# Expert loops of a two-layer diffusion trunk: the loading queue issues the next step's first gate and up matrices before the current step's down matrices

## The chip, the cores and the metric

The kernel runs on one core of one Trainium2 chip. The metric is the device time of one execution in microseconds (us); of the kernel before there are three timed runs, whose median counts, and one more execution that was profiled. TensorE does the matrix products, VectorE, ScalarE and GpSimd the elementwise work, and SyncE (SP) issues nearly all loads of weights from HBM. A load is issued by SP, travels through 16 DMA engines, and is reported by a semaphore when it has landed in the core's on-chip memory.

## The reference, cut to what matters

Two groups of 128 tokens (context and latent) pass through two layers. In each layer a mixer (attention in layer 0, convolution and recurrence in layer 1) is followed by a mixture of experts, and the change lies in that last part alone:

```python
scores = jax.nn.sigmoid((xt @ w_router).astype(jnp.float32))
_, idx = lax.top_k(scores + router_bias.astype(jnp.float32), TOP_K)     # 8 of 64 experts for a token
...
def expert_block(args):
    xb, e = args
    hb = jax.nn.silu(xb @ w_gate[e]) * (xb @ w_up[e])
    return hb @ w_down[e]
...
shared = (jax.nn.silu(xt @ ws_gate) * (xt @ ws_up)) @ ws_down
```

An expert has three float32 matrices of 1024 x 256, 1024 x 256 and 256 x 1024 elements, 1 MiB each. With 256 tokens and 8 experts for each, all 64 experts of a layer are used, so each layer reads 192 MiB of routed weights and 3 MiB of shared ones.

## The kernel before, in words

Every weight of an expert is read once. The experts are ranked by their number of tokens, and `STEPS` packs them into 28 steps per layer, each of 128 rows on TensorE: a step of kind T holds two experts of up to 64 tokens, M three (64, 32 and 32 tokens), D one (128) and Q four (32 each). The sequence is `TMMTTTTTMTTTTMTTTTMDMMTTMTDQ`, so there are 8 steps of kind M in a layer and 16 in all. The routed experts are numbered n = 1 to 64 in the order of the steps; n = 0 is the shared expert. In this text G(n) is the pair of loads of expert n's gate and up matrix (2 MiB, `load_gate_up`, line 508) and D(n) the load of its down matrix (1 MiB, `load_down`, line 511).

Step p on TensorE (function `step` under `experts`) is: `gate_up(p)` (line 1135: the gate and up products), the first half of the gathering of step p+1 (line 1123), the combining of step p-1 (line 1167), a transposition, the second half of the gathering, and `down(p)` (line 1158). The end of `gate_up(p)` counts up the semaphore `gu_done`, the two halves of `down(p)` count up `y_filled`. `gate_up(p)` waits for the G loads of all experts of its step, `down(p)` for their D loads.

The weights stand in two rings of U = 4 places. G(n) goes to place n % 4 of one ring and may be issued once `gate_up` of the step that held expert n-4 is done; D(n) goes to place n % 4 of the other, and may be issued once `down` of that step is done. `OWNER[n]` is the step of expert n. Both are issued by SP, which carries out its instructions strictly in the order of the program: while it waits for a semaphore, everything written behind that wait waits too. The program reads the number of an expert out of on-chip memory (`value_load`, on SP a TENSOR_LOAD and two register instructions) before it issues that expert's loads.

Before the change, SP does this for each step s from 1 on (lines 535 to 556): it reads the numbers of all experts of the step, issues the G loads of the step in order, each behind its own wait for `gu_done`, and then the D loads of the step, each behind its own wait for `y_filled`. Then comes the next step. The first loads (experts 0 to 3) stand ahead of this loop, or have no wait.

Two examples of the waits, worked out from `STEPS` and `OWNER`. Step 1 (M) holds experts 3, 4 and 5; step 2 (M) holds 6, 7 and 8; step 3 (T) holds 9 and 10. G(6) waits for `gate_up(0)`, G(7), G(8) and G(9) for `gate_up(1)`, D(5) for `down(0)`, D(7) to D(9) for `down(1)`, D(10) for `down(2)`. Step 8 (M) holds 19, 20 and 21, step 9 (T) 22 and 23: G(21) and G(22) wait for `gate_up(7)`, G(23) for `gate_up(8)`, D(21) for `down(7)`, D(23) for `down(8)`.

Of the kernel before, what the change touches and what calls it, by code (L numbers as in the profile page):

```python
# [25 lines left out]
NE, FE = 64, 256  # L26
# [12 lines left out]
U = 4  # L39
# [8 lines left out]
def plan():  # L48

    column = {"T": STATIC + DOUBLE, "D": STATIC, "M": M0, "Q": NE - 4 * QUADS}  # L50
    steps, n = [], 1
    for i, kind in enumerate(SEQUENCE):
        m = len(WIDTHS[kind])
        steps += [(kind, column[kind] if i else 0, m, n)]
        column[kind] += m if i else 0
        n += m
    return steps


def rank_of(c):  # L60

    i, k = (c - M0) // 3, (c - M0) % 3
    return c if not M0 <= c < M0 + 3 * MIXED else M0 + i if k == 0 else M0 + MIXED + 2 * i + k - 1
# [10 lines left out]
STEPS = plan()  # L74
NS = len(STEPS)
OWNER = [None] + [s for s, (_, _, m, _) in enumerate(STEPS) for _ in range(m)]
# [70 lines left out]
def trunk_kernel(nc, A, out, place):  # L147
# [68 lines left out]
    with ctx:  # L216
# [3 lines left out]
        def sem(name):  # L220
            return ctx.enter_context(nc.semaphore(name))

        ncst = max(b for _, b in place.values())
        cst = sb("cst", [P, ncst])
        lmask = sb("lmask", [P, 8 * P], U8)
# [98 lines left out]
        eint = wk[:, 12160:12224].bitcast(I32)  # L324
# [35 lines left out]
        gu_in = [[sem(f"gu_in{l}_{k}") for k in range(U)] for l in range(2)]  # L360
        d_in = [[sem(f"d_in{l}_{k}") for k in range(U)] for l in range(2)]
# [10 lines left out]
        sh_g, sh_gu, sh_sg, sh_h, sh_y = (sem(f"sh_{k}") for k in ("g", "gu", "sg", "h", "y"))  # L372
# [5 lines left out]
        gu_done, sg_ready, hid_step, h_ready = sem("gu_done"), sem("sg_ready"), sem("hid_step"), sem("h_ready")  # L378
        t_done, hsT_ready, sl_ready = sem("t_done"), sem("hsT_ready"), sem("sl_ready")
        y_filled = sem("y_filled")  # L380
# [47 lines left out]
        def slot(n):  # L428
            if SLOT[n] == 3:
                return slot3[:, :, 0:order[n].shape[2]]  # L430
            return wring[:, SLOT[n], :].rearrange("p (c n) -> p c n", c=KC)[:, :, 0:order[n].shape[2]]
# [30 lines left out]
        def drained(eng, j):  # L462
            eng.wait_ge(ev_done, j + 1)
# [17 lines left out]
        @block.sync  # L481
        def _(sp):
            sp.dma_start(cvec[:, 0, :], A["c_ctx"].rearrange("(p c) -> p c", c=KC)).then_inc(cvec_in, 16)
            sp.dma_start(cvec[:, 1, :], A["c"].rearrange("a (p c) -> (a p) c", c=KC)).then_inc(cvec_in, 16)

            def load_tiles(a, b, early=()):
                for n in range(a, b):
                    if BEFORE[n] is not None and BEFORE[n] not in early:
                        sp.wait_ge(mm_done, tile_job[BEFORE[n]] + 1)
                    if n == 4:  # L490
                        sp.wait_ge(wt_in[2], 16)
                    if n == 3:
                        sp.dma_start(slot(n)[:, 0:4, :], order[n][:, 0:4, :]).then_inc(ada3_in, 16)
                        sp.dma_start(slot(n)[:, 4:8, :], order[n][:, 4:8, :]).then_inc(wt_in[SLOT[n]], 16)
                    else:
                        sp.dma_start(slot(n), order[n]).then_inc(wt_in[SLOT[n]], 16)
                    if n == 0:
                        sp.dma_start(cst[:, 0:early_cst], A["cst"][:, 0:early_cst]).then_inc(cst0_in, 16)
                        sp.dma_start(x[:, 0, :], A["x_prompt"][0]).then_inc(x_in, 16)
                        sp.dma_start(x[:, 1, :], A["x_sample"][0]).then_inc(x_in, 16)  # L500
                    if n == 4:
                        sp.dma_start(cst[:, early_cst:mid_cst], A["cst"][:, early_cst:mid_cst]).then_inc(cst_in, 16)
                    if n == 9:
                        sp.dma_start(cst[:, mid_cst:], A["cst"][:, mid_cst:]).then_inc(cst2_in, 16)

            def load_gate_up(k, wg, wu, s):
                for i, w in enumerate((wg, wu)):
                    sp.dma_start(gu_slot[k][:, i], w.rearrange("(p c) f -> p c f", c=KC)).then_inc(s, 16)  # L508

            def load_down(k, wd, s):  # L510
                sp.dma_start(d_slot[k], wd.rearrange("(p c) n -> p c n", c=2)).then_inc(s, 16)

            def of(w, l, e):
                return A[w][l, bass.ds(e, 1)].rearrange("a k n -> (a k) n") if not isinstance(e, int) else A[w][l, e]

            for l in range(2):
                load_tiles(T["in", 1, 3] if l else 0, T["out", l, 1] + 1)
                if l == 0:
                    drained(sp, AJ["v", NU - 1])
                else:  # L520
                    sp.wait_ge(o_ready, 2)
                sp.wait_ge(kv_out, 64)
                sp.wait_ge(mm_done, max(tile_job[n] for n in range(T["out", l, 0]) if SLOT[n] == FREE[l]) + 1)
                ring = RING[l]
                load_gate_up(ring[0], A["ws_gate"][l], A["ws_up"][l], gu_in[l][0])
                load_down(0, A["ws_down"][l], d_in[l][0])
                load_gate_up(ring[1], of("w_gate", l, 0), of("w_up", l, 0), gu_in[l][1])
                load_down(1, of("w_down", l, 0), d_in[l][1])
                sp.wait_ge(mm_done, tile_job[T["out", l, 0]] + 1)
                load_gate_up(ring[2], of("w_gate", l, 1), of("w_up", l, 1), gu_in[l][2])  # L530
                sp.wait_ge(xa_ready, 3 * (l + 1))
                load_down(2, of("w_down", l, 1), d_in[l][2])
                sp.wait_ge(mm_done, tile_job[T["out", l, 1]] + 1)
                sp.wait_ge(id_ready, l + 1)
                for s, (kind, c0, m, n0) in enumerate(STEPS):
                    if s == 0:
                        continue
                    ids = [sp.value_load(eint[0:1, r:r + 1], min_val=0, max_val=NE - 1) for r in map(rank_of, range(c0, c0 + m))]
                    for q in range(m):
                        n = n0 + q  # L540
                        if n == U:
                            sp.wait_ge(sh_gu, l + 1)
                        elif n > U:
                            sp.wait_ge(gu_done, l * NS + OWNER[n - U] + 1)
                        load_gate_up(ring[n % U], of("w_gate", l, ids[q]), of("w_up", l, ids[q]), gu_in[l][n % U])
                        if n < U:
                            load_down(n, of("w_down", l, ids[q]), d_in[l][n])
                    for q in range(m):
                        n = n0 + q
                        if n < U:  # L550
                            continue
                        if n == U:
                            sp.wait_ge(sh_y, l + 1)
                        elif n > U:
                            sp.wait_ge(y_filled, 2 * (l * NS + OWNER[n - U] + 1))
                        load_down(n % U, of("w_down", l, ids[q]), d_in[l][n % U])
                sp.wait_ge(flag_ready, l + 1)
                ov = OV[l]
                with sp.If(sp.value_load(flagi[0:1, 0:1], min_val=0, max_val=1) > 0):
                    sp.wait_ge(gu_done, (l + 1) * NS)  # L560
                    sp.wait_ge(y_filled, 2 * (l + 1) * NS)
                    with sp.Fori(0, NE) as e:
                        sp.wait_ge(ov["y"], 4 * e)
                        load_gate_up(0, of("w_gate", l, e), of("w_up", l, e), ov["in"])
                        load_down(0, of("w_down", l, e), ov["in"])
                    sp.wait_ge(ov["y"], 4 * NE)
                if l == 0:

                    sp.wait_ge(gu_done, (l + 1) * NS)
                    load_tiles(T["in", 1, 0], T["in", 1, 3], early=range(T["in", 1, 0]))  # L570
                    sp.wait_ge(x_ready, 4)
            sp.wait_ge(xn_ready, 9)
            sp.dma_start(out["y_prompt"][0], fin[:, 0, :]).then_inc(y_out, 16)
            sp.wait_ge(xn_ready, 10)
            sp.dma_start(out["y_sample"][0], fin[:, 1, :]).then_inc(y_out, 16)
# [1615 lines left out]
```

## Time and profile before

| | |
|---|---|
| timed runs | 1529.01, 1532.91, 1534.88 us; median 1532.91 us |
| profiled execution | 1529.24 us, of which 1527.1 us are the span between its first and last instruction |
| TensorE busy | 1394.5 us (91% of the span) |
| VectorE, ScalarE, GpSimd busy | 587.7, 330.9 and 106.0 us |
| loads issued by SP and other hardware queues | 498.03 MB |
| mean rate of all loads | 337 GB/s over the span |

The expert loop of layer 0 runs from about 263 to 752 us of the span, that of layer 1 from about 1020 to 1504 us: together nearly two thirds of it. A row of the profile names the line, the engine and the operation, then output<-input; PE is TensorE, SPq is SP's queue of instructions. In brackets stands for how long the engine was idle just before the row, and what ended the idle time.

### The profile page before, as it was taken

The page shows a single profiled execution, that of the slowest core. Times are in us where ns is not written, and L with a number is a line of the kernel's source. Part 1 is how long each engine was busy: PE and PEld are TensorE (multiplying, and loading weights), DVE is VectorE, ACT ScalarE, POOL GpSimd, SP SyncE. Part 2 cuts the span into 40 slices and gives each one's busy share as a digit, 9 for nine tenths or more (in the row PEclk, how much of TensorE's full clock was granted, in tenths as well). Part 3 has the DMA queues.
Part 4 walks back from the last instruction along what each step waited for, and adds up shares of the span by engine and source line. Part 5 has one row for each costly group of instructions (what it writes and reads, how often), then busy time and mean ns, then how long its engine had stood idle before and what let it go on. Part 6 is the DMA issues. An engine that isn't in the chain of part 4 may idle for free.

```text
span 1527.1 us, 22444 instructions
## 1 busy us (share of the span) xinstructions
PE 1394.5 (91%) x9065; PEld 687.7 (45%) x9065; DVE 587.7 (38%) x1300; ACT 330.9 (22%) x626; POOL 106.0 (7%) x158
## 2 busy tenths in 40 slices
PE   4899898899999999889899988898999999998994
PEld 1345557344444454344444445473444444443441
DVE  1125625333333333333446255353334333333333
ACT  1101422111222122121310324221112112211222
POOL 3400000000000000000221053100000000000002
PEclk9999989999999999999999999999999999999997
DMA  9997754799999999999985445748999999999992
GB/s 329 363 339 250 249 219 162 296 381 419 414 394 418 408 417 419 401 399 399 393 290 186 149 165 179 280 170 348 389 419 412 411 419 407 419 390 417 419 418 122
DMA packets 106248, 514.54 MB, mean 337 GB/s; under 512 B 9577, under 2 KB 10772, under 8 KB 56096
## 3 DMA queue, kind: packets, MB, share of 16 engines
q1 hardware_dynamic: 100112, 498.03, 82.5%
q0 software_dynamic: 6032, 15.06, 3.0%
q8 instruction: 74, 1.21, 0.3%
q14 instruction: 30, 0.25, 0.0%
HBM read 507.68 MB, written 2.24 MB: 334 GB/s over the span
## 4 chain that ended last, share of the span: by engine, by line
PE 68%; DMA 20%; DVE 5%; ACT 3%; issue 2%; SPq 2%; POOL 0%; DVEq 0%; ACTq 0%
PE bank L1135 25%; DMA big<-in_w_up_dram 16%; PE bank L747 11%; PE bank L1158 8%; PE bank L1123 6%; PE bank L1167 5%; PE bank L735 4%; DMA big<-in_w_in_attn_dram 2%; PE bank L762 2%; PE bank L1076 1%; DMA big<-in_w_ada_dram 1%; SPq L508 1%; PE bank L715 1%; PE bank L1085 1%; ACT big L1369 1%
## 5 line engine op out<-in xcount | busy, mean ns | idle before, releaser
L1135 PE MATMUL bank<-big 128*32 128x512 f32 (+2 forms) x2304 | 408.2, 615 | 49.1 <-DMA big<-in_w_up_dram 47.4
L1135 PEld LDWEIGHTS bank<-big 128*32 128x32 f32 (+2 forms) x2304 | 137.6, 128 | 314.3 <-issue 314.3
L1158 PE MATMUL bank<-big 128*32 128x512 f32 (+1 forms) x1152 | 204.4, 597 | 0.0
L747 PE MATMUL bank<-big,hT 128*128 128x512 f32 (+1 forms) x416 | 177.1, 586 | 7.7 <-DMA big<-in_w_in_attn_dram 4.8
L1123 PEld LDWEIGHTS bank<-onehot,big 128*128 128x128 bf16 x2688 | 151.2, 98 | 43.6 <-issue 43.3
L1123 PE MATMUL bank<-onehot,big 128*128 128x128 bf16 x2688 | 168.4, 219 | 0.0
L1440 ACT ACTIVATE big<-bank,sl 128x512 bf16<-128x512 f32 x108 | 74.2, 687 | 359.9 <-PE bank L1158 359.9
L1167 PE MATMUL bank<-big,back 128*128 128x512 bf16 x648 | 149.0, 379 | 0.0
L1884 DVE TENSOR_TENSOR big<-big,bank 128x256 f32<-128x256 f32 x56 | 23.6, 421 | 316.2 <-ACT big L1432 316.2
L1910 DVE SCALAR_TENSOR_TENSOR xn<-bank,sl,big 128x512 f32<-128x512 f32 x108 | 81.1, 751 | 128.1 <-ACT big L1440 128.1
L747 PEld LDWEIGHTS bank<-big,hT 128*128 128x128 f32 x416 | 79.7, 193 | 103.6 <-issue 97.0
L1158 PEld LDWEIGHTS bank<-big 128*32 128x32 f32 (+1 forms) x1152 | 58.7, 124 | 102.3 <-issue 97.1
L1432 ACT ACTIVATE big<-bank 128x256 f32<-128x256 f32 x56 | 21.5, 383 | 339.4 <-PE bank L1135 339.4
L1167 PEld LDWEIGHTS bank<-big,back 128*128 128x128 bf16 x648 | 60.9, 98 | 64.9 <-issue 1.7
L1892 DVE COPY big<-bank 128x256 f32<-128x256 f32 x56 | 23.8, 425 | 160.4 <-PE bank L1146 160.4
L641 POOL TENSOR_TENSOR x<-x,xn 128x512 f32<-128x512 f32 x8 | 9.9, 1259 | 1080.7 <-DVE xn L1954 1080.7
L1915 DVE TENSOR_TENSOR big<-xn,big 128x512 bf16<-128x512 f32 x108 | 74.2, 687 | 5.3
L1444 ACT ACTIVATE big<-xn 128x512 bf16<-128x512 f32 x108 | 67.5, 625 | 16.2 <-DVE xn L1910 16.2
L762 PE MATMUL bank<-big,cT 128*32 128x512 f32 x384 | 51.1, 667 | 18.8 <-DMA big<-in_w_ada_dram 18.8
L735 PE MATMUL bank<-big,hT 128*128 128x512 f32 x128 | 56.0, 596 | 0.0
L1428 ACT ACTIVATE big<-bank 128x512 f32<-128x512 f32 x56 | 33.4, 597 | 71.5 <-PE bank L1123 71.5
L1879 DVE COPY big<-bank 128x512 f32<-128x512 f32 x56 | 38.7, 692 | 7.5 <-PE bank L1123 5.9
(314 smaller groups left out, 1071.7 us busy)
## 6 DMA issues: line engine op xcount, KB each, us to landing
big<-in_w_gate_dram SPq DMA_DIRECT2D x128, 1024.0 KB, 11.7
big<-in_w_up_dram SPq DMA_DIRECT2D x128, 1024.0 KB, 13.8
big<-in_w_down_dram SPq DMA_DIRECT2D x128, 1024.0 KB, 13.8
big<-in_w_ada_dram SPq DMA_DIRECT2D x23, 2048.0 KB, 12.2
big<-in_w_in_rec_dram SPq DMA_DIRECT2D x8, 2048.0 KB, 11.3
big<-in_w_in_attn_dram SPq DMA_DIRECT2D x4, 2048.0 KB, 16.8
big<-in_w_out_attn_dram SPq DMA_DIRECT2D x2, 2048.0 KB, 11.2
big<-in_w_out_rec_dram SPq DMA_DIRECT2D x2, 2048.0 KB, 11.7
```

Of the source, the lines that this page charges most:

```text
L735: mm = pe.matmul(bk[:, :], hT[:, c, g * P:(g + 1) * P], slot(T["out", l, half])[:, c, :], start=(c == 0), stop=(c == KC - 1))
L747: mm = pe.matmul(bk[:, 0:w.shape[2]], hT[:, c, g * P:(g + 1) * P], w[:, c, :], start=(c == 0), stop=(c == KC - 1))
L762: mm = pe.matmul(bk[ROWS * q:ROWS * (q + 1), :], cT[:, c, :], w[:, c, :], start=(c < NT), stop=(c >= KC - NT))
L1123: mm = pe.matmul(bk[:, i * P:(i + 1) * P], xb[:, n // 3, n % 3, c, :], onehot[:, b, n // 3, :], start=(n == 0), stop=(n == 5))
L1135: mm = pe.matmul(gub[r, :], hg[:, b, c, r], gu_slot[RING[l][(n0 + q) % U]][:, :, c, :], start=(c == 0), stop=(c == KC - 1))
L1158: mm = pe.matmul(yb[half][r, :], hsT[:, f, r], d_slot[(n0 + q) % U][:, f, half * 512:(half + 1) * 512], start=(f == 0), stop=(f == 1))
L1167: pe.matmul(acc[2 * g + half][:, :], back[:, g * P:(g + 1) * P], ysp[:, a, half * 512:(half + 1) * 512], start=False, stop=False)
L1440: act.activation(ysp[:, 0, half * 512:(half + 1) * 512], yb[half][:, :], ACT.Copy, scale=sl[:, 1:2]).then_inc(y1_ready, 1)
L1444: act.activation(ysp[:, 1, half * 512:(half + 1) * 512], rem[:, half * 512:(half + 1) * 512], ACT.Copy).then_inc(y2_ready, 1)
L1879: dve.tensor_copy(hg[:, b, 4:8, :], gub[:, :].rearrange("p (c t) -> p c t", c=4)).then_inc(hgb_ev, 1)
L1910: dve.scalar_tensor_tensor(out=rem[:, h], in0=yb[half][:, :], scalar=sl[:, 1:2], in1=ysp[:, 0, h], op0=ALU.mult, op1=ALU.subtract).then_in ...
L1915: ins = dve.tensor_tensor(ysp[:, 2, h], rem[:, h], ysp[:, 1, h], ALU.subtract)
```

## The change

The loop on SP is written anew with two helpers. `next_gate_up` reads the number of one expert, waits for its place in the ring and issues its G loads; `next_down` does the wait and the load of one D. In step s, SP now issues the G loads of the step that are still missing, then the first G of step s+1, and only then the D loads of step s. Nothing is added or removed: the same loads with the same waits, in another order. Only the first G of a step moves, and with it the reading of its expert's number. The reading of the other numbers moves too, each to just ahead of its own G.

```diff
+                ids = {}
+
+                def next_gate_up(n, c):
+                    ids[n] = sp.value_load(eint[0:1, rank_of(c):rank_of(c) + 1], min_val=0, max_val=NE - 1)
+                    if n == U:
+                        sp.wait_ge(sh_gu, l + 1)
+                    elif n > U:
+                        sp.wait_ge(gu_done, l * NS + OWNER[n - U] + 1)
+                    load_gate_up(ring[n % U], of("w_gate", l, ids[n]), of("w_up", l, ids[n]), gu_in[l][n % U])
+
+                def next_down(n):
+                    if n == U:
+                        sp.wait_ge(sh_y, l + 1)
+                    elif n > U:
+                        sp.wait_ge(y_filled, 2 * (l * NS + OWNER[n - U] + 1))
+                    load_down(n % U, of("w_down", l, ids[n]), d_in[l][n % U])
+
                 for s, (kind, c0, m, n0) in enumerate(STEPS):
                     if s == 0:
                         continue
-                    ids = [sp.value_load(eint[0:1, r:r + 1], min_val=0, max_val=NE - 1) for r in map(rank_of, range(c0, c0 + m))]
                     for q in range(m):
-                        n = n0 + q
-                        if n == U:
-                            sp.wait_ge(sh_gu, l + 1)
-                        elif n > U:
-                            sp.wait_ge(gu_done, l * NS + OWNER[n - U] + 1)
-                        load_gate_up(ring[n % U], of("w_gate", l, ids[q]), of("w_up", l, ids[q]), gu_in[l][n % U])
-                        if n < U:
-                            load_down(n, of("w_down", l, ids[q]), d_in[l][n])
+                        if n0 + q not in ids:
+                            next_gate_up(n0 + q, c0 + q)
+                        if n0 + q < U:
+                            next_down(n0 + q)
+                    if s + 1 < NS:
+                        next_gate_up(STEPS[s + 1][3], STEPS[s + 1][1])
                     for q in range(m):
-                        n = n0 + q
-                        if n < U:
-                            continue
-                        if n == U:
-                            sp.wait_ge(sh_y, l + 1)
-                        elif n > U:
-                            sp.wait_ge(y_filled, 2 * (l * NS + OWNER[n - U] + 1))
-                        load_down(n % U, of("w_down", l, ids[q]), d_in[l][n % U])
+                        if n0 + q >= U:
+                            next_down(n0 + q)
```

On SP, at the end of step 1 of layer 0, the rows before are these: G(5) with its wait, D(4) and D(5), the numbers of step 2's three experts (one of three readings is shown), and then G(6) with its wait.

```order
L508 ISA [waits gu_done]
L508 DMA big<-in_w_gate_dram 128x2048
L508 DMA big<-in_w_up_dram 128x2048
L511 DMA big<-in_w_down_dram 128x2048 [waits sh_y]
L511 DMA big<-in_w_down_dram 128x2048 [waits y_filled]
L538 TENSOR_LOAD big
L538 ISA x2
...
L508 ISA [waits gu_done]
L508 DMA big<-in_w_gate_dram 128x2048
L508 DMA big<-in_w_up_dram 128x2048
```

In the changed kernel, at the same place, G(6) follows G(5), and D(4) and D(5) come behind it.

```order
L508 ISA [waits gu_done]
L508 DMA big<-in_w_gate_dram 128x2048
L508 DMA big<-in_w_up_dram 128x2048
L538 TENSOR_LOAD big
L538 ISA x2
L508 ISA [waits gu_done]
L508 DMA big<-in_w_gate_dram 128x2048
L508 DMA big<-in_w_up_dram 128x2048
L511 DMA big<-in_w_down_dram 128x2048 [waits sh_y]
L511 DMA big<-in_w_down_dram 128x2048 [waits y_filled]
```

What moved there is G(6) with its number, past the two D loads and their waits.

On SP in step 8, of kind M, the rows before are G(21), the three D loads of experts 19 to 21, the numbers of step 9, and G(22).

```order
L508 ISA [waits gu_done]
L508 DMA big<-in_w_gate_dram 128x2048
L508 DMA big<-in_w_up_dram 128x2048
L511 DMA big<-in_w_down_dram 128x2048 [waits y_filled] x3
L538 TENSOR_LOAD big
L538 ISA x2
...
L508 ISA [waits gu_done]
L508 DMA big<-in_w_gate_dram 128x2048
L508 DMA big<-in_w_up_dram 128x2048
```

In the changed kernel G(22) stands ahead of the three D loads.

```order
L508 ISA [waits gu_done]
L508 DMA big<-in_w_gate_dram 128x2048
L508 DMA big<-in_w_up_dram 128x2048
L538 TENSOR_LOAD big
L538 ISA x2
L508 ISA [waits gu_done]
L508 DMA big<-in_w_gate_dram 128x2048
L508 DMA big<-in_w_up_dram 128x2048
L511 DMA big<-in_w_down_dram 128x2048 [waits y_filled] x3
```

What moved is G(22), past three D loads of which the last waits for a later event than G(22) does. The instructions of the other engines keep their order.

## Rows read from the trace of the kernel before

**Rows 1.** The page: its heading, gate-up and down products, issues of down loads

```profile
span 1527.1 us, 22444 instructions
...
L1135 PE MATMUL bank<-big 128*32 128x512 f32 (+2 forms) x2304 | 408.2, 615 | 49.1 <-DMA big<-in_w_up_dram 47.4
...
L1158 PE MATMUL bank<-big 128*32 128x512 f32 (+1 forms) x1152 | 204.4, 597 | 0.0
...
big<-in_w_down_dram SPq DMA_DIRECT2D x128, 1024.0 KB, 13.8
```

**Rows 2.** Waits of SP's queue: us in total, times, longest

```profile
SPq L511 <- PE bank L1158: 294.3, 42, 7.7
```

**Rows 3.** Windows in layer 0: stretch, length, busy time by engine, clock, DMA share, GB/s

```profile
253.00:293.00 40.00, 39.17 (x287) 22.17 (x287) 15.16 (x36) 5.47 (x11) 0.00 (x0) 1.00 0.73 282
293.00:313.00 20.00, 14.68 (x113) 5.55 (x115) 5.47 (x12) 2.93 (x5) 0.00 (x0) 0.83 1.01 415
313.00:333.00 20.00, 19.63 (x168) 9.04 (x161) 6.63 (x15) 3.88 (x7) 0.00 (x0) 1.00 0.91 341
333.00:413.00 80.00, 77.09 (x556) 36.41 (x557) 30.85 (x66) 17.12 (x29) 0.00 (x0) 1.00 1.01 419
413.00:433.00 20.00, 18.84 (x158) 8.68 (x152) 6.49 (x14) 3.50 (x6) 0.00 (x0) 1.00 0.93 364
643.00:653.00 10.00, 10.00 (x84) 4.30 (x83) 5.46 (x12) 2.52 (x4) 0.00 (x0) 1.00 0.90 360
703.00:723.00 20.00, 20.00 (x131) 8.90 (x124) 8.77 (x17) 5.49 (x10) 0.00 (x0) 1.00 0.96 388
```

**Rows 4.** Windows in layer 1, the same columns

```profile
1079.00:1099.00 20.00, 18.16 (x128) 8.32 (x122) 8.46 (x17) 5.72 (x10) 0.00 (x0) 1.00 0.94 368
1369.00:1389.00 20.00, 16.53 (x168) 7.44 (x164) 6.49 (x14) 3.50 (x6) 0.00 (x0) 1.00 0.89 362
```

**Rows 5.** Timeline of layer 0, steps 1 and 2: start, length, SP's issues, one gate-up

```profile
270.92 0.33 SPq L508 DMA_DIRECT2D big<-in_w_gate_dram  x1
...
279.16 5.54 SPq L511 DMA_DIRECT2D big<-in_w_down_dram  x2
286.99 0.34 SPq L508 DMA_DIRECT2D big<-in_w_gate_dram  x1
...
291.53 0.33 SPq L508 DMA_DIRECT2D big<-in_w_gate_dram  x1
...
305.86 9.88 PE L1135 MATMUL bank<-big 128*32 128x512 f32 x64 [5.32 <-DMA big<-in_w_up_dram]
```

**Rows 6.** Timeline of layer 1: first issue for steps 2 and 21, and their gate-ups

```profile
1047.88 0.33 SPq L508 DMA_DIRECT2D big<-in_w_gate_dram  x1
...
1062.16 8.91 PE L1135 MATMUL bank<-big 128*32 128x512 f32 x64 [5.27 <-DMA big<-in_w_up_dram]
...
1372.93 0.33 SPq L508 DMA_DIRECT2D big<-in_w_gate_dram  x1
...
1385.41 7.07 PE L1135 MATMUL bank<-big 128*32 128x512 f32 x64 [3.47 <-DMA big<-in_w_up_dram]
```

**Rows 7.** Timeline of SP, layer 0: pairs of down loads in steps 3, 9, 22, 25

```profile
316.84 8.51 SPq L511 DMA_DIRECT2D big<-in_w_down_dram  x2
...
417.33 8.52 SPq L511 DMA_DIRECT2D big<-in_w_down_dram  x2
...
641.19 8.51 SPq L511 DMA_DIRECT2D big<-in_w_down_dram  x2
...
695.92 8.52 SPq L511 DMA_DIRECT2D big<-in_w_down_dram  x2
```

**Rows 8.** Timeline of TensorE, layer 0: gate-ups of steps 7 and 8, down of step 8

```profile
391.11 7.04 PE L1135 MATMUL bank<-big 128*64 128x512 f32 x32
...
409.16 7.07 PE L1135 MATMUL bank<-big 128*32 128x512 f32 x64 [1.78 <-DMA big<-in_w_up_dram]
...
421.81 3.64 PE L1158 MATMUL bank<-big 128*32 128x512 f32 x32
```

## The prediction

> **What bounds the kernel now.** I read the page first. TensorE is the busy engine, and its costliest group, the gate-up products, stood idle for 49.1 us, of which 47.4 us were ended by the landing of an up matrix [rows 1]. The reader is to see that the down products beside them have no idle time ahead of them at all. So the question is why up matrices land late.
>
> The windows answer it [rows 3]. From 333 to 413 us the 16 DMA engines are busy 1.01 of the time, which is what a full stretch shows, and move 419 GB/s. A load of 1 MiB (1.0486 MB) then takes 1.0486 MB / 419 GB/s = 2.50 us. A step of two experts has six such loads, 15.0 us, and one of three experts nine, 22.5 us. On TensorE a step takes 16.27 us: gate-up of step 7 starts at 391.11, and step 8 could have started at 409.16 - 1.78 = 407.38 [rows 8]. So in the steps of three experts (M) the loads set the pace, in those of two (T) TensorE does by a little, and the loads use the T steps to catch up. Summed over a layer the loads win: 64 x 7.5 = 480 us against 28 x 16.27 = 456 us. While the DMA engines are full, no order of the same loads makes the loop faster. What an order can give is time in which they are not full.
>
> Those times are the other windows: shares of 0.73 to 0.96 [rows 3], and 0.94 and 0.89 [rows 4]. The lost time of a stretch is (1.01 - share) x length: 11.2, 2.0, 1.6, 1.1 and 1.0 us in layer 0; 1.4 and 2.4 us in layer 1. The last view is SP's queue: ahead of D loads it waits 294.3 us for down products, 42 times [rows 2]. Most of that is harmless, because loads issued earlier are still moving. It matters where the queue of loads runs dry.
>
> **The start of a layer.** G(5) is issued at 270.92. G(6) could be issued then too, since it waits for gate_up(0) as G(5) does, but it stands behind D(4) and D(5), which wait for the shared experts' down and for down(0), and goes out at 286.99 [rows 5]. The change issues it some 15 us earlier, into idle DMA engines. That is not worth 15 us, because the next loads, G(7) and G(8), wait for gate_up(1) in either order and go out from 291.53 on. What changes is that they find the DMA engines empty, not busy with G(6). A batch of two G on empty engines is in the trace at step 21 of layer 1: first issue at 1372.93, gate-up at 1385.41, 12.48 us [rows 6]. So gate_up(2) would start at 291.53 + 12.48 = 304.01 where it started at 305.86: **1.85 us**. In layer 1 the issue is at 1047.88, so 1060.36 for 1062.16: **1.80 us** [rows 6]. Upper bound: the whole wait of 5.32 and 5.27 us [rows 5, 6]; lower bound 0. I take the worked values, since the nearest row is of the same kind of batch.
>
> **Pairs of downs that block a G.** In steps 3, 9, 22 and 25 of layer 0 a pair of down loads takes SP 8.51 to 8.52 us [rows 7]: the second one waits for the down product of the step before, and the G behind it, whose place has been free since the gate-up before that, waits with it. After the change this G stands ahead of the pair, so the DMA engines have two more loads (5.0 us) to do during those 8.5 us. The windows show a loss at each of these places: **2.0** (313 to 333), **1.6** (413 to 433), **1.1** (643 to 653) and **1.0 us** (703 to 723) [rows 3]; in layer 1 the one at step 3 is plain, **1.4 us** (1079 to 1099) [rows 4]. All are smaller than 5.0 us, so I count them as closed. Bounds: 0 for each if the loss is made by something else, and the figure itself. The 2.4 us from 1369 to 1389 stay: G(49) at 1372.93 is issued when gate_up(20) ends, and no down stands ahead of it.
>
> **What the moved loads are paid with.** D loads go out later. In a T step the D loads now wait for the gate-up of the step before, at about 391.11 - 9.2 = 381.9 us for a down product at 391.11 + 12.65 = 403.8 (gate-up to down is 421.81 - 409.16 = 12.65 [rows 8]). That leaves 21.9 us. A down load lands 13.8 us after its issue at the median [rows 1], and two more loads ahead of it make 18.8. Covered, by 3 us. In an M step cover is thin: after the up load that starts its gate-up, the queue now holds one G and three D, 5 x 2.50 = 12.5 us, and the product needs the last D after 12.65 us. The trace before cannot show such a wait, since there the three D came after 7.5 us. Where it appears, the next G, which has already landed, waits less, so most of it is taken back. I take 0.1 us for each of the 16 M steps, **1.6 us**; the bounds are 0 and 1.25 us each, half a load.
>
> The readings of expert numbers cost nothing: after D(5) is out (279.16 + 5.54 = 284.70), three readings take until 286.99, so at most 0.76 us for one [rows 5], and the one that now stands between two G lies beside the 5.0 us that the first of them moves. If the DMA engines are empty there, it costs at most 0.76 us once per layer.
>
> **The sum.** 1.85 + 1.80 + 2.0 + 1.6 + 1.1 + 1.0 + 1.4 = 10.75 us, less 1.6, is **9.15 us**. The profiled execution took 1529.24 us (span 1527.1 [rows 1], 2.1 us around it), so 1520.1 us. That execution lies 3.7 us below the median of the timed runs, 1532.91, so on their scale I forecast 1532.91 - 9.15, about **1523.7 us**. Half a per cent, 7.7 us, is about what a measurement of this kernel can tell from no change: the three runs alone differ by 5.9 us.
>
> A rule speaks against the change. The Trainium skill, page "DMA: Bandwidth & Descriptors", section "Bandwidth", puts the limit of loads from HBM at about 358 GB/s for a core (when its neighbour streams too). By that, as an estimate, a load takes 2.93 us and the 186 loads of experts 3 to 64 take 545 us, more than the 490 us of 253 to 743 us; there would be no gap to close, and the sum would shrink to the start terms (1530.9 us, the first rival's time). The trace disagrees, with its 419 GB/s [rows 3].
>
> **The rivals.**
>
> *The gaps only move* (no change). The places in the rings are freed by TensorE alone, and a G that is issued early brings forward the moment at which SP has nothing it may issue. The 2.4 us at 1369 us, which no order removes, speak for it [rows 4]; against it speaks that at each place of [rows 7] a G was free to go. Then only the start terms stay: 3.65 - 1.6 = 2.05 us, so 1530.9 us.
>
> *Late downs* (slower). In the M steps the third D lands after its product is ready, and the waits are not taken back because the next step's loads are late by as much. At half a load each, 16 x 1.25 = 20 us, against 10.75 gained: 9.25 us slower, 1542.2 us. It decides from 10.75 / 16 = 0.67 us per M step on. For it speaks the cover of 0.15 us; against it, that the gate-up behind an M step is itself behind these same loads, so that one wait replaces another.
>
> *The clock comes back too* (faster still). Behind the two long waits the gate-ups took 9.88 and 8.91 us [rows 5, 6], where the others take 7.07 [rows 8]; the granted clock from 293 to 313 us was 0.83 of full [rows 3], a mixture of 2.4 and 1.2 GHz. If waits of some 3.5 us no longer do this, as in step 21 of layer 1 (3.47 us, and 7.07 us behind it [rows 6]), 2.81 + 1.84 = 4.65 us more come back, and if the downs cost nothing: 10.75 + 4.65 = 15.4 us, 1517.5 us. The Trainium skill, "TensorE: Matmul & The Clock Gate", "Part 1: The HAM clock gate", says that an idle TensorE falls to 1.2 from 2.4 GHz; the rows agree only in part, since that 3.47 us wait cost nothing.
>
> **How the numbers follow.** Chances: forecast 0.50, gaps only move 0.28, clock too 0.15, late downs 0.07. The range reaches from the clock case less the 3 us by which runs lie apart from their median, 1514, to the case of the moved gaps plus 3 us, 1534; it leaves out late downs and little else. Of the forecast's own 0.50 I put 0.36 above 7.7 us, since its two least certain terms (1.1 and 1.0) just decide that. So faster 0.36 + 0.15 = 0.51, same 0.14 + 0.28 = 0.42, slower 0.07.
>
> **What would show it.** Right: G(6) issued at about 272 us, gate_up(2) near 304; DMA shares of 1.0 where [rows 3] has 0.90 to 0.96; a sum of waits for up matrices below 47.4 us by some 9. Wrong: a wait of the down products (line 1158) for in_w_down in the M steps; or shares that dip as before, at other times. The forecast fails if the lost time is not made by SP's order but by the DMA engines themselves, or if a wait of TensorE that is removed in one step comes back in the next.

## The result, and the profile after

The changed kernel took 1512.95 us (median of 4 runs, 1512.51 to 1513.58), beside 1530.96 us for the kernel before (4 runs, 1527.58 to 1534.88): a ratio of 0.9882, 95% interval [0.9863, 0.9900]. That is 18.0 us faster, about twice the 9.15 us that was forecast, and just below the range. The profiled execution took 1513.58 us, 15.7 us less than the profiled one of before.

The page of the changed kernel (its lines from 1135 on lie 8 further down, so 1143 is gate-up and 1166 the down product) shows the same three groups as [rows 1]:

```profile
span 1511.8 us, 22444 instructions
...
L1143 PE MATMUL bank<-big 128*32 128x512 f32 (+2 forms) x2304 | 406.4, 614 | 34.1 <-DMA big<-in_w_up_dram 32.3
...
L1166 PE MATMUL bank<-big 128*32 128x512 f32 (+1 forms) x1152 | 204.4, 597 | 1.3 <-DMA big<-in_w_down_dram 1.3
...
big<-in_w_down_dram SPq DMA_DIRECT2D x128, 1024.0 KB, 14.2
```

These three rows explain the span. Waits for up matrices fell by 47.4 - 32.3 = 15.1 us, gate-up's own busy time by 408.2 - 406.4 = 1.8 us, and the down products now wait 1.3 us: 15.1 + 1.8 - 1.3 = 15.6, and the span fell by 15.3 us.

SP's queue waits nearly as long as before in total, but ahead of other loads. Its waits of before, of which [rows 2] holds one, had this beside it:

```profile
SPq L508 <- PE bank L1135: 385.8, 53, 15.1
```

In the changed kernel the two are:

```profile
SPq L508 <- PE bank L1143: 524.3, 54, 13.3
SPq L511 <- PE bank L1166: 145.0, 26, 6.7
```

The sum is 669.3 us, where it was 680.1 us. What SP waits for has changed sides: it now stands mostly ahead of a G, and half as long ahead of a D.

The start of layer 0 is nearly as foretold (1.85 us were forecast). In the timeline G(6) leaves at 273.75, ahead of D(4) and D(5), and gate_up(2) starts 1.4 us sooner behind G(5) than in [rows 5] (305.29 - 271.74 = 33.55 us, where it was 305.86 - 270.92 = 34.94):

```profile
271.74 0.34 SPq L508 DMA_DIRECT2D big<-in_w_gate_dram  x1
...
273.75 0.35 SPq L508 DMA_DIRECT2D big<-in_w_gate_dram  x1
...
279.96 5.54 SPq L511 DMA_DIRECT2D big<-in_w_down_dram  x2
...
305.29 8.77 PE L1143 MATMUL bank<-big 128*32 128x512 f32 x64 [3.94 <-DMA big<-in_w_up_dram]
```

These windows lie at about the same steps as [rows 3] (start of the layer, then steps 3, 9, 22 and 25 of layer 0) and [rows 4]; by the end the steps come some 16 us sooner:

```profile
253.80:293.80 40.00, 39.17 (x287) 22.17 (x287) 15.16 (x36) 5.48 (x11) 0.00 (x0) 1.00 0.76 292
293.80:313.80 20.00, 16.06 (x135) 6.39 (x133) 5.46 (x12) 2.93 (x5) 0.00 (x0) 0.91 1.00 414
...
313.80:333.80 20.00, 19.64 (x165) 9.95 (x162) 7.53 (x16) 4.49 (x8) 0.00 (x0) 1.00 1.01 419
413.80:433.80 20.00, 18.60 (x152) 9.25 (x150) 6.94 (x17) 3.50 (x6) 0.00 (x0) 1.00 1.01 418
633.00:653.00 20.00, 20.00 (x172) 9.41 (x165) 7.52 (x16) 4.49 (x8) 0.00 (x0) 1.00 0.97 393
703.00:723.00 20.00, 20.00 (x132) 10.70 (x130) 7.22 (x15) 4.29 (x8) 0.00 (x0) 1.00 1.01 418
1069.30:1089.30 20.00, 20.00 (x136) 8.72 (x130) 8.63 (x17) 5.34 (x9) 0.00 (x0) 1.00 1.01 420
1355.00:1375.00 20.00, 15.91 (x148) 7.09 (x140) 6.49 (x14) 3.50 (x6) 0.00 (x0) 0.91 0.98 396
```

The window of step 22 is 20 us long here and was 10 us in [rows 3]. As step 22 now starts 6 us sooner, it answers to this stretch of the kernel before:

```profile
639.00:659.00 20.00, 20.00 (x171) 9.48 (x164) 7.51 (x16) 4.48 (x8) 0.00 (x0) 1.00 0.91 358
```

The reader is to look at the last column too, not only at the share before it. From 313 to 333 us the rate was 341 GB/s before and is 419 now. Over the whole part of each loop in which the loads set the pace, the same view gives this, before:

```profile
293.00:743.00 450.00, 425.07 (x3211) 197.49 (x3213) 161.50 (x347) 90.48 (x155) 0.00 (x0) 0.98 1.00 407
1049.00:1489.00 440.00, 418.05 (x3163) 196.18 (x3159) 159.72 (x345) 88.86 (x153) 0.00 (x0) 0.98 1.00 411
```

and after:

```profile
293.80:733.00 439.20, 423.11 (x3207) 195.91 (x3209) 161.56 (x347) 90.53 (x155) 0.00 (x0) 0.98 1.01 416
1039.00:1475.00 436.00, 419.17 (x3183) 195.93 (x3184) 160.87 (x347) 90.23 (x155) 0.00 (x0) 0.99 1.01 416
```

Time lost against 419 GB/s was 450 x (1 - 407/419) + 440 x (1 - 411/419) = 12.9 + 8.4 = 21.3 us, and is 439.2 x 3/419 + 436 x 3/419 = 6.3 us. The difference, 15.0 us, is about the whole change of the span, 15.3. (One GB/s in the rounding of a row is 1.1 us of each loop.) The Trainium skill, "DMA: Bandwidth & Descriptors", section "Bandwidth", gives about 358 GB/s for each core when both cores of a pair stream at once. This kernel runs on one core, and its trace shows 416 GB/s over 439 us, so that the rule which the prediction held against the change is for another case than this one.

### The profile page after: what moved, and what is told of

It reads as the page before. It is cut to its first block, busy times and chain, and to the rows that moved or that the text cites. A ratio compares the mean times of both kernels' runs of the same rounds, so it can differ in the third digit from the quotient of the medians.

```text
span 1511.8 us, 22444 instructions
## 1 busy us (share of the span) xinstructions
PE 1391.0 (92%) x9065; PEld 685.0 (45%) x9065; DVE 587.7 (39%) x1300; ACT 331.2 (22%) x626; POOL 106.2 (7%) x158
## 4 chain that ended last, share of the span: by engine, by line
PE 73%; DMA 15%; DVE 5%; ACT 3%; SPq 2%; issue 1%; POOL 0%; DVEq 0%; ACTq 0%
PE bank L1143 26%; PE bank L755 11%; DMA big<-in_w_up_dram 11%; PE bank L1166 9%; PE bank L1131 7%; PE bank L1175 6%; PE bank L743 4%; DMA big<-in_w_in_attn_dram 2%; PE bank L1084 1%; DMA big<-in_w_ada_dram 1%; PE bank L770 1%; PE bank L1093 1%; PE bank L723 1%; DMA big<-in_w_down_dram 1%; ACT big L1377 1%
## 5 line engine op out<-in xcount | busy, mean ns | idle before, releaser
L1143 PE MATMUL bank<-big 128*32 128x512 f32 (+2 forms) x2304 | 406.4, 614 | 34.1 <-DMA big<-in_w_up_dram 32.3
## 6 DMA issues: line engine op xcount, KB each, us to landing
big<-in_w_in_rec_dram SPq DMA_DIRECT2D x8, 2048.0 KB, 11.8
big<-in_w_out_rec_dram SPq DMA_DIRECT2D x2, 2048.0 KB, 11.7
```

The lines of the kernel that those rows point to most:

```text
L1143: mm = pe.matmul(gub[r, :], hg[:, b, c, r], gu_slot[RING[l][(n0 + q) % U]][:, :, c, :], start=(c == 0), stop=(c == KC - 1))
```

## The experiments

**Theory A**: the gain is made where a pair of D loads blocked a G that was free to go, behind M steps and at the start of a layer, and the sum left out places or made them too small. **Rival B**: the gain is spread over all steps, because SP now runs ahead everywhere. Beside them stand the rivals of the prediction. Each kernel is the changed one but for the lines shown. Gains are worked out as (1 - ratio) x the median of the kernel before on the same chip (1532.06 to 1533.18 us); the intervals are some 2 to 3 us to each side, so that a difference of two gains of less than about 3 us can't be told from nothing by the timed runs alone.

**The reading of numbers alone** (`reads`). No G is moved; only the reading of each number stands just ahead of its own G.

```diff
-                    if s + 1 < NS:
+                    if s + 1 < NS and s in ():
```

> No G moves past a D in this one: SP keeps the order of the kernel before, and only the reading of each expert's number is moved from the head of its step to just ahead of that expert's own G. Theory A (the gain comes from G loads that no longer stand behind a D whose wait ends later): no change, within 3 us of the kernel before. Rival C (the gain comes from SP reading fewer numbers between a D and the next G): 5 to 10 us faster.

Measured: 1529.45 us (12 runs), ratio 0.9981 [0.9968, 0.9995], 2.9 us faster. The reading was not free. The window from 313 to 333 us shows where it acted, 367 GB/s where [rows 3] has 341:

```profile
313.00:333.00 20.00, 19.95 (x169) 8.50 (x164) 6.49 (x14) 3.50 (x6) 0.00 (x0) 1.00 0.93 367
```

So two or three readings (at most 0.76 us each) between the last D and the next G are part of the same gap. Not all that is gained there lasts in this trace: gate_up(8) of layer 0 starts 2.1 us sooner after gate_up(3) than before, but gate_up(27) of layer 1 starts 1.7 us later after gate_up(0), because waits came back in between.

**The start of a layer alone** (`first`): `s == 1`.

> The first G of the next step goes ahead of the D loads in step 1 alone (G(6) ahead of D(4) and D(5)), in both layers. Theory A: gate_up(2) starts 1.4 to 1.9 us earlier in each layer, 3 to 4 us faster in all, and up to 3 us more where its slow clock does not come. Rival B (every step with a G moved ahead has its share, because the queue of loads is longer everywhere): 1 us or less.

Measured: 1527.24 us (12 runs), 0.9968 [0.9955, 0.9980], 4.9 us faster, 2.0 more than the reading alone, which the intervals don't tell from nothing.

**Behind the M steps** (`behind_m`): steps 3, 9, 14, 22 and 25 of both layers, where the pair of D loads of a T step stands behind the last D loads of an M step.

```diff
+                    if s + 1 < NS and s in (3, 9, 14, 22, 25):
```

> The first G of the next step goes ahead of the D loads only in the steps of two experts that follow one of three (steps 3, 9, 14, 22 and 25). Theory A: the windows in which the DMA engines were not full close here, 10 to 14 us faster of the 18 us of the whole change. Rival B: 5 of 26 steps have some 4 us of it. Rival D (late downs): not tested here, the down products of steps of three experts have the same loads ahead of them as before.

Measured: 1518.54 us (6 runs), 0.9914 [0.9897, 0.9930], 13.2 us faster, 10.3 more than the reading alone. Ten of the 52 moves make most of the gain.

**The changed kernel again** (`whole`), beside those three.

> The changed kernel once more, on the same chip as the parts beside it: 15 to 19 us faster than the kernel before, both theories. Its runs lie within about 1 us of each other where those of the kernel before lie several us apart.

Measured: 1513.79 us (5 runs), 0.9880 [0.9862, 0.9898], 18.4 us faster.

**The M steps alone** (`m_steps`): `s in (2, 8, 13, 18, 20, 21, 24)`, where the moved G stands ahead of three D, the only steps in which the prediction saw thin cover for the downs.

> The first G of the next step goes ahead of the D loads only in steps of three experts (2, 8, 13, 18, 20, 21 and 24). Theory A: the DMA engines were full there already, so no gain, 0 to 3 us; the third D lands later, down products may wait by 1 to 2 us in all, as the profile of the whole change shows (1.3 us). Rival B: 5 us faster or more. Rival D (late downs cost what the other steps gain): 3 us slower or more.

Measured: 1529.88 us (12 runs), 0.9974 [0.9961, 0.9988], 4.0 us faster, 1.1 more than the reading alone, which the intervals don't tell from nothing. No down product waits:

```profile
L1166 PE MATMUL bank<-big 128*32 128x512 f32 (+1 forms) x1152 | 204.4, 597 | 0.0
```

This takes the ground from "late downs".

**All other steps** (`others`): `s in (4, 5, 6, 7, 10, 11, 12, 15, 16, 17, 19, 23, 26)`.

> The first G of the next step goes ahead of the D loads only where neither the step nor the one before it holds three experts, or the step holds one (4 to 7, 10 to 12, 15 to 17, 19, 23 and 26). Theory A: the DMA engines are full and no G is held up, no change, within 3 us. Rival B: 13 of 26 steps have half of the gain, 8 us or more.

Measured: 1529.50 us (12 runs), 0.9979 [0.9964, 0.9994], 3.2 us faster, 0.3 more than the reading alone. Rival B falls: half of the moves do nothing that can be measured. The reading and the four parts beyond it make 2.9 + 2.0 + 10.3 + 1.1 + 0.3 = 16.6 us, and the whole change 18.4, the same within the intervals.

**No neighbouring M steps** (`apart`). The whole change, and the steps in an order without two M in a row.

```diff
-SEQUENCE = "TMMTTTTTMTTTTMTTTTMDMMTTMTDQ"
+SEQUENCE = "TMTMTTTTMTTTTMTTTTMDMTMTMTDQ"
```

> The changed kernel with the sequence of steps written so that no two steps of three experts follow each other (TMTMTTTTMTTTTMTTTTMDMTMTMTDQ), the same number of each kind. Theory A: what is left after the change is the wait of gate_up in the second of two neighbouring steps of three experts (3.9, 4.8, 3.5 and 4.1 us, and 1.7 to 2.9 us of slow clock behind each), where two G wait for the gate-up before them; these go, and some of their lost time comes back elsewhere because the loads are the bound: 5 to 15 us faster than the whole change. If the loads are the bound everywhere already, no change from it.

Measured: 1512.73 us (5 runs), 0.9875 [0.9854, 0.9897], 19.2 us faster: the same as the changed kernel, and not the 5 to 15 us better that Theory A expected first. The wait that stood ahead of step 2 stands ahead of step 3, the M step that now comes later:

```profile
299.80 7.09 PE L1143 MATMUL bank<-big 128*64 128x512 f32 x32
319.66 8.77 PE L1143 MATMUL bank<-big 128*32 128x512 f32 x64 [3.54 <-DMA big<-in_w_up_dram]
```

This one other order of the steps, which spreads the heavy ones, gains nothing. That fits the prediction's view that the waits that are left belong to the amount of loads (480 us against 456 us of products).

**The seven places of the sum** (`named`). Exactly the moves that the prediction gave a term, for what that sum is worth.

```diff
-                    if s + 1 < NS:
+                    if s + 1 < NS and s in ((1, 3, 9, 22, 25), (1, 3))[l]:
```

> The first G of the next step is moved only at the seven places that the prediction's sum counts: behind steps 1, 3, 9, 22 and 25 of layer 0 and behind steps 1 and 3 of layer 1. The numbers are read just ahead of each G, as in all of these kernels (reading alone gave 2.9 us, the seven moves should add their own). Theory A (the places were right, and the sum was short because other places of the same kind were left out): the seven terms give about what was forecast, 9 to 11 us beyond the 2.9 us, so 12 to 14 us below the kernel before. Rival B (the terms themselves are too large, the loops' gaps are spread over every step behind an M step in both layers): 4 to 7 us beyond the reading, 7 to 10 us below the kernel before.

Measured: 1517.41 us (5 runs), 0.9904 [0.9884, 0.9924], 14.7 us faster, 11.8 more than the reading alone, and above both expectations. At step 3 of layer 0, the rate from 313 to 333 us is 415 GB/s:

```profile
313.00:333.00 20.00, 20.00 (x173) 9.41 (x166) 7.51 (x16) 4.48 (x8) 0.00 (x0) 1.00 1.01 415
```

What that place is worth is read from the start of gate_up(3) to that of gate_up(8). In the kernel before the first one starts at

```profile
325.33 7.09 PE L1135 MATMUL bank<-big 128*64 128x512 f32 x32 [0.37 <-DMA big<-in_w_up_dram]
```

and the second at 409.16 [rows 8], 83.83 us later; with the seven moves they start at

```profile
323.67 7.09 PE L1143 MATMUL bank<-big 128*64 128x512 f32 x32
...
404.30 7.07 PE L1143 MATMUL bank<-big 128*32 128x512 f32 x64
```

which is 80.63 us: 3.2 us at a place that had a term of 2.0. The reading alone gave 2.1 us of it in its trace.

**The places that were left out** (`missed`): step 14 of layer 0, and steps 9, 14, 22 and 25 of layer 1.

```diff
-                    if s + 1 < NS:
+                    if s + 1 < NS and s in ((14,), (9, 14, 22, 25))[l]:
```

> The move is made only at the five places of the same kind that the prediction's sum left out: behind step 14 of layer 0 and behind steps 9, 14, 22 and 25 of layer 1. Theory A: they hold what was missing of the measured gain, 4 to 6 us beyond the 2.9 us of the reading, so 7 to 9 us below the kernel before. Rival B': these places were rightly left out and the gain there is below 1.5 us beyond the reading; what was missing then lies in the terms that were counted, each larger than read from one execution.

Measured: 1525.64 us (9 runs), 0.9963 [0.9948, 0.9977], 5.7 us faster, 2.8 more than the reading alone. That lies between the two expectations, and the intervals don't tell 2.8 from nothing. Beside the other moves the same places count for 18.4 - 14.7 = 3.7 us (`whole` less `named`) or 3.1 (`whole` less `named_together`, below). So places of the same kind were left out, but they hold only a part of what was missing.

**The numbers read together, as before the change** (`together`), with all G moved; `number` reads the number of one expert.

```diff
                     if s + 1 < NS:
+                        for q in range(STEPS[s + 1][2]):
+                            number(STEPS[s + 1][3] + q, STEPS[s + 1][1] + q)
                         next_gate_up(STEPS[s + 1][3], STEPS[s + 1][1])
```

> The whole change, but all numbers of the next step are read together ahead of its first G, as in the kernel before, not each just ahead of its own G. If the 2.9 us of the reading are a gain apart from the move (SP stands between the last issue and the next G while DMA engines run dry), this kernel loses 2 to 3 us against the changed one and comes to 15 to 16 us below the kernel before. If the move already covers the reading, because a G of 5.0 us of transfers lies ahead of it, it is at the changed kernel's 18 us within 1 us.

Measured: 1512.99 us (5 runs), 0.9877 [0.9857, 0.9897], 18.8 us faster: nothing is lost that can be measured. So the 2.9 us are no term beside the move. That fits a reading that costs time only where the queue has run dry; where G is ahead of the D loads, that gap is gone.

**The further numbers read ahead of the D loads** (`under_d`), so that SP's wait for a down product covers them.

```diff
                     if s + 1 < NS:
                         next_gate_up(STEPS[s + 1][3], STEPS[s + 1][1])
+                        for q in range(1, STEPS[s + 1][2]):
+                            number(STEPS[s + 1][3] + q, STEPS[s + 1][1] + q)
```

> The whole change, and the numbers of the further experts of the next step are read behind its first G and ahead of the D loads, whose waits cover the reading; no reading stands between two further G of a step any more. If reading still costs DMA time in the changed kernel, 1 to 2 us faster than it, 19 to 20 us below the kernel before; if the reading in the changed kernel is covered by transfers in flight, the same as it within 1 us.

Measured: 1513.21 us (5 runs), 0.9876 [0.9855, 0.9897], 19.0 us faster, the same as the changed kernel. No version in this study is measurably faster than the changed kernel.

**The seven places, with the numbers read together everywhere** (`named_together`): the seven moves, each with the numbers of its step, and nothing else of the change.

```diff
+                    moved = s in ((1, 3, 9, 22, 25), (1, 3))[l]
...
+                    if s + 1 < NS and not moved:
+                        for q in range(STEPS[s + 1][2]):
+                            number(STEPS[s + 1][3] + q, STEPS[s + 1][1] + q)
```

> The move at the seven places of the prediction's sum alone, as in the run with the moves at these places, but with all numbers of a step read together ahead of its first G at every step, as in the kernel before: nothing of the reading is spread any more. If the reading is a term of its own (2.9 us, by the run of the reading alone), the seven moves give 11.8 us without it: 11 to 12.5 us below the kernel before, close to the 10.75 us that the prediction's terms add up to. If the moves cover the reading at the places where it costs, as the run of the whole change with the numbers read together suggests, 14 to 15.5 us below the kernel before.

Measured: 1518.25 us (6 runs), 0.9900 [0.9880, 0.9920], 15.3 us faster. The seven moves alone are worth some 15 us, without the readings being spread. In this trace, too, gate_up(8) of layer 0 starts 80.63 us after gate_up(3).

## Why the prediction was wrong in size

**The mechanism stands.** A D load that waits for a down product held back a G whose place was free; moving ten such G of a T step gives most of the gain (`behind_m`), the start of the layers a little (`first`), all other moves nothing that can be measured (`others`, `m_steps`). The gain came out larger than forecast because terms of the sum were too small and places were left out.

Beyond what the reading alone does, the traces show the gain of `behind_m` at steps 22 and 25. From gate_up(22) to gate_up(27) `reads` takes 89.38 us in layer 0 and 90.09 in layer 1:

```profile
647.24 7.09 PE L1143 MATMUL bank<-big 128*64 128x512 f32 x32
...
736.62 7.07 PE L1143 MATMUL bank<-big 128*32 128x512 f32 x64 [1.49 <-DMA big<-in_w_up_dram]
...
1401.78 7.09 PE L1143 MATMUL bank<-big 128*64 128x512 f32 x32
...
1491.87 7.07 PE L1143 MATMUL bank<-big 128*32 128x512 f32 x64 [2.73 <-DMA big<-in_w_up_dram]
```

`behind_m` takes 84.67 and 84.84 us:

```profile
644.93 7.09 PE L1143 MATMUL bank<-big 128*64 128x512 f32 x32
...
729.60 7.07 PE L1143 MATMUL bank<-big 128*32 128x512 f32 x64
...
1394.48 7.09 PE L1143 MATMUL bank<-big 128*64 128x512 f32 x32
...
1479.32 7.07 PE L1143 MATMUL bank<-big 128*32 128x512 f32 x64
```

That is 4.7 + 5.3 = 10.0 us of the 12.6 by which the two profiled spans differ (1529.5 and 1516.9 us; the medians differ by 10.9). At step 3 of layer 0 the move gave 3.1 us and the reading alone 2.1.

**The step that failed is the size of "pairs of downs that block a G".** The prediction said that "the lost time of a stretch is (1.01 - share) x length", which made 2.0 + 1.6 + 1.1 + 1.0 + 1.4 = 7.1 us. The rate in the last column of the same rows says more. Against 419 GB/s, 341 over 20 us loses 3.7 us, 364 loses 2.6, 360 over 10 us loses 1.4, 388 loses 1.5 [rows 3], and 368 loses 2.4 [rows 4]: 11.7 us. With the two start terms (3.65) that is 15.3 us for the seven places, where the terms as forecast made 10.75; measured were 15.3 (`named_together`) and 14.7 (`named`). In these stretches the DMA engines moved fewer bytes than in proportion to their busy share. The window of step 22 was also cut too short: over 639 to 659 us the loss is 2.0 us by the share and 2.9 by the rate, where the term had 1.1.

What the places gave is worked out from gate-up to gate-up, as shown for step 3 of layer 0. In the trace of `named` the five pairs shortened the loops by 3.2 (step 3), 2.0 (step 9), 2.2 (steps 22 and 25 together) and 2.4 us (layer 1), 9.8 in all. In that of the changed kernel it is 3.2, 2.0, 3.6 and 2.4, 11.1 in all. The two differ at steps 22 and 25, from gate_up(22) to gate_up(27), which take 88.54 us before

```profile
649.24 7.09 PE L1135 MATMUL bank<-big 128*64 128x512 f32 x32
...
737.78 7.07 PE L1135 MATMUL bank<-big 128*32 128x512 f32 x64 [1.39 <-DMA big<-in_w_up_dram]
```

and 84.94 us in the changed kernel:

```profile
643.09 7.09 PE L1143 MATMUL bank<-big 128*64 128x512 f32 x32
...
728.03 7.07 PE L1143 MATMUL bank<-big 128*32 128x512 f32 x64
```

Both sums are nearer to the 11.7 of the rate than to the 7.1 of the share, and lie between them.

**The places that were left out** are the second part: 2.8 us for five more of the same kind (`missed` less `reads`), four of them in layer 1, where the prediction counted one "plain" place. At steps 9 and 14 of layer 1 the kernel before has windows of 394 to 401 GB/s at a share of 0.99 or 1.00, which by the share are worth at most 0.4 us each. One of them:

```profile
1253.00:1273.00 20.00, 18.83 (x167) 9.15 (x158) 7.19 (x16) 3.89 (x7) 0.00 (x0) 1.00 0.99 394
```

Steps 22 and 25 of layer 1 show almost no loss before (windows of 415 to 419 GB/s), and matter all the same: time that was gained ahead of them is lost there again if their G stays where it was. From gate_up(22) to gate_up(27) of layer 1 it is 85.57 us before, 88.04 in `named`, which has no move there, and 85.67 in the changed kernel. Before:

```profile
1403.96 8.70 PE L1135 MATMUL bank<-big 128*64 128x512 f32 x32 [2.26 <-DMA big<-in_w_up_dram]
...
1489.53 7.07 PE L1135 MATMUL bank<-big 128*32 128x512 f32 x64 [0.61 <-DMA big<-in_w_up_dram]
```

In `named`:

```profile
1389.79 7.09 PE L1143 MATMUL bank<-big 128*64 128x512 f32 x32 [1.10 <-DMA big<-in_w_up_dram]
...
1477.83 7.07 PE L1143 MATMUL bank<-big 128*32 128x512 f32 x64 [2.43 <-DMA big<-in_w_up_dram]
```

In the changed kernel:

```profile
1387.66 7.09 PE L1143 MATMUL bank<-big 128*64 128x512 f32 x32
...
1473.33 7.07 PE L1143 MATMUL bank<-big 128*32 128x512 f32 x64
```

In the six variants without this move (`reads`, `first`, `m_steps`, `others`, `named`, `named_together`) the stretch is 2.5 to 4.5 us longer than before; in the changed kernel and the five others that have the move in the same order of steps it is between 0.8 us shorter and 0.1 us longer.

**The deduction of 1.6 us** was of the right size in this trace, but not where it was put. The changed kernel does show down waits, 1.3 us in all, in two steps of layer 1 only (24, and 27, which is no M step); its second profiled execution, `whole`, shows 0.7 us, and the M steps alone show none. Put together, 15.3 us by the rate for the seven places, 2.8 for the other places, less the 1.3 us of down waits, make 16.8 us, beside 15.7 us between the two profiled executions and 18.0 and 18.4 us between medians. The parts taken from timed runs have intervals of 2 to 3 us, so that no closer agreement could be more than luck.

**The reading of numbers.** "The readings of expert numbers cost nothing" holds for the changed kernel: there it makes no measurable difference how they are placed (`together`, `under_d`). In the kernel before they do cost time, 2.9 us. The move covers this too, so it is a share of the gap that the rate measures, and not a further term.

**One part stays open.** The profiled execution of before lay 3.7 us below the median of the three runs known then and 1.7 below that of the four, and between the two profiled executions the gain is 15.7, not 18 us. The forecast carried its sum over to the median as it was. On one chip the runs of the kernel before lie 10.1 us apart (1528.04 to 1538.12 in 23 runs), those of the changed kernel 3.2 us (1511.51 to 1514.74, but in 5 runs). That slower executions of before lose more at the same gaps would fit, but no trace of such an execution was taken, so it was only argued.

**The other steps.** The start was right: 1.4 and 1.8 us in the profile for 1.85 and 1.80 (in layer 1 the 12.48 us from the first issue to gate_up(2), 1038.16 to 1050.64 in the rows below, are those of the forecast), and 2.0 net in the timed runs. "The gaps only move" falls by `behind_m`, though part of it is true late in layer 1 of `named`, as shown above. "The clock comes back too" gave 0.1 of its 4.65 us at the two gate-ups it was about: the waits ahead of step 2 only shrank to 3.94 and 3.48 us, and the gate-up behind them still took 8.77 us (9.88 before) and, in layer 1, 9.96 (8.91 before), at granted clocks of 0.81 and 0.71 of full speed. The 1.8 us by which gate-up's busy time fell come from other steps. The rows of layer 1:

```profile
1038.16 0.33 SPq L508 DMA_DIRECT2D big<-in_w_gate_dram  x1
...
1050.64 9.96 PE L1143 MATMUL bank<-big 128*32 128x512 f32 x64 [3.48 <-DMA big<-in_w_up_dram]
```

"The 2.4 us from 1369 to 1389 stay" was right for TensorE and not for the DMA engines: a wait of 4.1 us now stands ahead of gate_up(21), where [rows 6] had 3.47, but the rate at that place rose from 362 to 396 GB/s.

## What to carry to other kernels

Where one in-order queue issues loads with waits for different events, put the load whose event comes first, and which is needed first, ahead; count the places at which the queue runs dry, for only those pay. Read lost transfer time from the rate against that of a full stretch, over the whole loop, and not from the busy share of the DMA engines: here the share saw 7.1 us at five places where the rate saw 11.7 and the traces gave 9.8 to 11.1. A place that shows no loss before can hold one as soon as the places ahead of it are mended. When a cost that was put at nothing turns out to be real, see whether it lies in the same gap before adding it.

## What the runs showed of the hardware

The share and the rate part where SP holds loads back and the queue runs low. In a full stretch 1.01 goes with 419 GB/s, so 0.91 would go with 378; the stretch from 313 to 333 us moved 341 [rows 3]. At 0.94 it would be 390, and was 368 [rows 4]. How many loads were under way in these stretches was not counted.

The same wait can leave TensorE fast or slow: 3.47 us were followed by a gate-up of 7.07 us [rows 6], at a granted clock of 1.00, and 3.48 us, in the row above, by one of 9.96 us, at 0.71 of full speed. What decides between them no run here shows.

The gaps may make the time unsteady too. The kernels in which the pairs of steps 3 and 9 of layer 0 still blocked a G lie 7.4 to 8.5 us apart in 12 runs each (`reads`, `first`, `m_steps`, `others`), those in which they no longer did 1.1 to 5.8 us, but in 4 to 6 runs. Part of this is the smaller number of runs, and `missed`, in which they still blocked one, lies only 5.5 us apart in 9 runs: the difference is not shown.
